# The spread row of the recurrent branch as three rounded parts, behind the score products

### What is the reference?

```python
b = jnp.cumsum(fc, axis=-1)
dmat = b[..., :, None] - b[..., None, :] + ic[..., None, :]
dmat = jnp.where(causal, dmat, -jnp.inf)
m_t = jnp.maximum(m_inter, jnp.max(dmat, axis=-1))
scores = jnp.einsum('bhtd,bhsd->bhts', qc, kc) * jnp.exp(dmat - m_t[..., None])
```

### What was edited?

A second tile of three rounded parts, `ml_term`, is zeroed beside `term` and filled from row 7 by five VectorE instructions, each behind a semaphore of the one before; they stand between the end of the row arithmetic and the five that fill `term`. Parts lie at partitions 0, 32 and 64; `pick` has ones there for the head. The spread product of a head becomes one float32r product over 72 rows, and it goes behind the two score products instead of ahead of them.

```diff
+        ml_term = ffa[0][:, 2, :]
+        TERMS = 64 + FXH
...
             none = ident[:, 0:1]
-            nc.vector.tensor_scalar(term, none.broadcast_to([P, S]), 0.0, None, ALU.mult)
+            for rows in (term, ml_term):
+                nc.vector.tensor_scalar(rows, none.broadcast_to([P, S]), 0.0, None, ALU.mult)
...
                                            op0=ALU.mult, op1=ALU.subtract).then_inc(rows_done, 1)
+            ve.wait_ge(rows_done, 3)
+            nc.vector.tensor_copy(ml_term[0:FXH, :], row[:, 7, :]).then_inc(ml_term_part, 1)
+            ve.wait_ge(ml_term_part, 1)
+            less_hi(row[:, 7, :], row[:, 7, :], ml_term[0:FXH, :]).then_inc(ml_term_part, 1)
+            ve.wait_ge(ml_term_part, 2)
+            nc.vector.tensor_copy(ml_term[32:32 + FXH, :], row[:, 7, :]).then_inc(ml_term_part, 1)
+            ve.wait_ge(ml_term_part, 3)
+            nc.vector.tensor_copy(row[:, 6, :], ml_term[32:32 + FXH, :].bitcast(F32)).then_inc(ml_term_part, 1)
+            ve.wait_ge(ml_term_part, 4)
+            nc.vector.tensor_tensor(ml_term[64:64 + FXH, :], row[:, 7, :], row[:, 6, :],
+                                    ALU.subtract).then_inc(ml_term_part, 1)
             nc.vector.tensor_copy(term[0:FXH, :], row[:, 0, :]).then_inc(term_part, 1)
...
-            def all_rows(i):
-
-                return ident[0:FXH, i:i + 1].broadcast_to([FXH, P])
-
             def mlstm_score(i):
                 if i >= 2:
                     te.wait_ge(ml_weight, i - 1)
                 s, m = bank[2 * (i % 2)], bank[1 + 2 * (i % 2)]
-                mm(m[:, 0:S], all_rows(i), row[:, 7, :], start=True, stop=True)
                 mm(s[:, 0:S], v[:, 4 + i, 0:P], v[:, i, :], start=True, stop=True)
-                mm(s[:, S:3 * P], v[:, 4 + i, P:S], v[:, i, P:S], start=True, stop=True).then_inc(ml_score, 1)
+                mm(s[:, S:3 * P], v[:, 4 + i, P:S], v[:, i, P:S], start=True, stop=True)
+                te.wait_ge(ml_term_part, 5)
+                mm(m[:, 0:S], pick[0:TERMS, i:i + 1].broadcast_to([TERMS, P]), ml_term[0:TERMS, :],
+                   start=True, stop=True).then_inc(ml_score, 1)
```

More of the change, by code:

```diff
@@ L337, in build_kernel @@
         term_part = sem("term_part")
+        ml_term_part = sem("ml_term_part")
         cols_turned = sem("cols_turned")
@@ L2565, in _ @@
             now = [None, None]
-            TERMS = 64 + FXH
             def fx_scores(j):
```

### What does the profiler show before the change?

One profiled execution on the slowest core, in us unless ns is written; L12 is line 12 of the kernel. 1 busy time (PEld: TensorE's weight loads), 2 busy tenths in 40 slices (PEclk: granted clock), 3 DMA queues, 4 the chain that ended last, 5 costly groups with the idle time before them and its releaser, 6 DMA issues.

```text
span 1035.2 us, 15770 instructions
## 1 busy us (share of the span) xinstructions
PE 1017.5 (98%) x6374; PEld 872.3 (84%) x6374; DVE 714.2 (69%) x1123; ACT 540.3 (52%) x846; POOL 91.7 (9%) x143
## 2 busy tenths in 40 slices
PE   8998999999999999999999999999999999999997
PEld 8976888888889957888888889999779988888885
DVE  5998866666667696657766678748756457656654
ACT  6336545455454596555545553545655445444442
POOL 4000390000010131000000021000000000000000
PEclk9999999999999999999999999999999999999999
DMA  9983656666636404755766646554245345665631
GB/s 267 250 203 103 200 176 194 203 198 179 200 82 212 156 1 123 224 163 169 219 202 183 202 133 216 173 163 164 82 163 178 107 148 177 191 204 176 201 125 41
DMA packets 189327, 174.71 MB, mean 169 GB/s; under 512 B 13028, under 2 KB 164708, under 8 KB 189255
## 3 DMA queue, kind: packets, MB, share of 16 engines
q1 hardware_dynamic: 187280, 169.67, 54.2%
q10 hardware_dynamic: 1398, 3.12, 0.9%
q0 software_dynamic: 576, 0.92, 0.3%
HBM read 171.76 MB, written 1.93 MB: 168 GB/s over the span
## 4 chain that ended last, share of the span: by engine, by line
PE 88%; DVE 6%; ACT 4%; issue 1%; POOL 0%; DMA 0%; ACTq 0%; POOLq 0%; DVEq 0%
PE bank L1982 15%; PE bank L1984 15%; PE bank L1983 15%; PE bank L2050 11%; PE bank L2054 11%; PE bank L2053 5%; PE bank L2051 5%; DVE split_lo L1167 2%; PE bank L2234 2%; DVE xn L1184 1%; ACT xn L740 1%; PE bank L2434 1%; DVE v L1685 1%; PE bank L2006 1%; PE bank L2650 1%
## 5 line engine op out<-in xcount | busy, mean ns | idle before, releaser
L1167 DVE TENSOR_TENSOR split_lo<-raw,split_hi 128x2048 fp32r<-128x2048 f32 (+1 forms) x159 | 356.5, 2247 | 140.7 <-ACT split_hi L700 140.4
L700 ACT ACTIVATE split_hi<-raw 128x2048 fp32r<-128x2048 f32 (+1 forms) x159 | 297.5, 1874 | 88.7 <-PE bank L1984 82.2
L2050 PE MATMUL bank<-xn,split_hi 128*128 128x512 f32 x480 | 190.5, 397 | 0.7 <-DVE xn L1184 0.7
L2054 PE MATMUL bank<-xn,split_hi 128*128 128x512 f32 x480 | 189.9, 396 | 0.0
L1982 PE MATMUL bank<-xn,split_hi 128*128 128x256 f32 (+2 forms) x496 | 143.1, 289 | 2.3 <-DVE xn L1184 1.6
L1983 PE MATMUL bank<-xn,split_hi 128*128 128x256 f32 (+2 forms) x496 | 140.2, 283 | 0.0
L1984 PE MATMUL bank<-xn,split_lo 128*128 128x256 f32 (+2 forms) x496 | 140.1, 283 | 0.0
L2053 PE MATMUL bank<-xn,split_lo 128*128 128x256 f32 x480 | 133.6, 278 | 0.0
L2051 PE MATMUL bank<-xn,split_lo 128*128 128x256 f32 x480 | 133.2, 277 | 0.0
L1982 PE MATMUL bank<-split_hi,ffa_hi 128*128 128x512 f32 x320 | 124.9, 390 | 0.0
L1984 PE MATMUL bank<-split_hi,ffa_lo 128*128 128x512 f32 x320 | 124.5, 389 | 0.0
(11 more groups left out here) (344 smaller groups left out, 1342.2 us busy)
## 6 DMA issues: line engine op xcount, KB each, us to landing
raw<-in_ffn_w_in SPq DMA_DIRECT2D x88, 512.0 KB, 5.1
raw<-in_w_ff SPq DMA_DIRECT2D x32, 1024.0 KB, 5.5
raw<-in_ffn_w_out SPq DMA_DIRECT2D x22, 1024.0 KB, 5.0
raw<-in_w_in SPq DMA_DIRECT2D x14, 1024.0 KB, 5.2
raw<-in_w_xkv SPq DMA_DIRECT2D x8, 1024.0 KB, 5.4
raw<-in_a_pw_w SPq DMA_DIRECT2D x12, 512.0 KB, 7.3
raw<-in_a_pw_w SPq DMA_DIRECT2D x4, 1024.0 KB, 9.7
raw<-in_b_w_in SPq DMA_DIRECT2D x4, 1024.0 KB, 5.9
```

The lines of the kernel that those rows point to most:

```text
L700: nc.scalar.activation(split_slot[m % SPLITS][0][:, 0:n], raw[c % RAWS][:, 0:n], ACT.Copy).then_inc(split_hi, 1)
L1167: return nc.vector.tensor_tensor(dst, src, hi.bitcast(F32), ALU.subtract)
L2050: mm(whole, hi, xn_both[:, :, kt, :], start=kt == 0, stop=False)
L2054: x = mm(whole, hi, xn_both[:, :, kt, :], start=False, stop=kt == KT - 1)
```

### How long did it take before?

| | before |
|---|---|
| median of 3 runs | 1037.17 us (1036.7 to 1037.73) |
| the profiled execution | 1036.92 us, span 1035.2 us |
| PE (TensorE) busy | 1017.5 us, 98% of the span |
| DVE (VectorE) busy | 714.2 us, 69% |
| ACT (ScalarE) busy | 540.3 us, 52% |
| chain that ended last | PE 88%, DVE 6%, ACT 4% |

### Faster or slower?

About level: a run takes 0.23% more time than it did.

The kernel after takes 1039.76 us (median of 15 runs, 1038.41 to 1041.16), the kernel before 1037.54 us in the 15 runs beside and ahead of them: ratio 1.0023, 95% interval 1.0016 to 1.0029. It is slower by 2.2 us, twice the forecast of 1.1 us, and the median lies above the range I gave.

What follows compares the result with a forecast made beforehand. TensorE, busy for 98% of the span, was taken as the bound. A split about 1.84 us later, less 0.82 us from heads 2 and 3, plus some 0.1 us at the term scores, gave +1.1 us: 1038.3 us, range 1036.9 to 1039.3.

Steps and rivals of the forecast that it cites:

- forecast of 1.1 us: Whole kernel: slower by 1.1 us, to 1038.3 us; chance 0.84 of staying within 0.2%, 0.12 of slower.
- the split as the constraint: Fourth key chunk: TensorE already waits 0.22 us for VectorE's split, and that wait ends about 1.84 us later.
- the new steps cost about as much as the old five: VectorE, ahead of the term's five instructions: five more small ones in sequence, about 1.84 us again.
- the gain of heads 0 and 1: Spread products ahead of the fourth key chunk: 0.82 us saved, which only makes TensorE's wait for the split longer.
- the chunk behind the wait: Fourth key chunk: only the wait in front ending about 1.84 us later was counted, no change in the chunk's length.
- what heads 2 and 3 give back: Spread products behind the wait for the split: 0.82 us comes back, leaving TensorE about 1.0 us late.
- The extra zeroing: VectorE, far ahead of the new steps: the zeroing lies where VectorE has slack, no cost put in the sum.
- further 0.1 us of wait of the term scores: Term scores, waiting for the fourth weighting: with VectorE 1.84 us late, that wait adds some 0.1 us.
- another way to a loss: New VectorE chain runs longer than the old, nothing comes back behind it: about 1039.5 us; slower overall had chance 0.12.

### Why was the prediction right in its cause and wrong in its size?

**The main cause** of the 2.2 us is that five small VectorE steps, 1.84 us together, were put in front of a split that TensorE already waited for (a split is VectorE's subtraction that makes the low part of a weight chunk; this one belongs to the fourth key chunk, which stands between heads 1 and 2). The weight load's wait for it grew from 0.22 to 3.20 us: 1.96 us because the split came later, the rest because heads 0 and 1 were done sooner. The kernel before with these steps alone, its old product kept, took 1040.26 us against 1037.36 us; the whole change, with the five like steps that fill `term` taken out of the way of the split, took 1037.34 us.

**Right: the split as the constraint.** I said that the new steps cost about as much as the old five, that they move the split by 1.84 us, and that the gain of heads 0 and 1 only makes TensorE's wait longer. The new steps took 1.84 us. With the new product alone, no step added, the fourth key chunk started just as late as before (5.44 us behind the last scan of the gate rows).

**Wrong: the chunk behind the wait was taken to last as long as before.** This is the step that failed. My sum knew idle time only as lost time. Behind 3.01 us of idle the granted clock was 0.51 for 3.2 us, the 1.2 GHz level, and the 48 products of the chunk took 7.38 us and not 6.02: 1.36 us more. With the wait filled by 22 products whose result nobody reads the clock stayed at 1.00 and the chunk took 6.02 us. The Trainium skill, "TensorE: Matmul & The Clock Gate", section "What's actually happening", has 1.2 GHz as the level of an idle array and 2.4 GHz as that of a busy one; this trace agrees, with 0.51 behind the idle and 1.00 from 721.2 us on.

**Mis-sized: what heads 2 and 3 give back.** Their shorter products come behind the wait and make up for part of it. I put that at 0.82 us; it was 1.40 us. The new product takes 0.12 us on the chain where I took 0.21 us, and the first score product of a head fell from 0.63 to 0.43 us, which I had not looked at: before, it stood right behind the float32 spread product.

**Small terms left out.** A wait for the end of the row arithmetic stands in front of the new steps: the first of them starts 711.96 - 711.51 = 0.45 us behind the start of the instruction before it, where the term's first step had started 0.33 us behind the same instruction (711.31 - 710.98). So the wait costs 0.12 us:

```profile
710.98 0.41 DVE L1757 SCALAR_TENSOR_TENSOR scaled<-scaled 8x256 f32<-8x256 f32 x1
711.31 0.28 DVE L1759 CAST ffa_hi<-scaled 8x256 fp32r<-8x256 f32 x1
```

before, and after

```profile
711.51 0.41 DVE L1761 SCALAR_TENSOR_TENSOR scaled<-scaled 8x256 f32<-8x256 f32 x1
711.96 0.28 DVE L1764 CAST ffa_hi<-scaled 8x256 fp32r<-8x256 f32 x1
```

The Trainium skill, "VectorE: DVE Perf Modes", section "The DRAIN you can't avoid", found that a semaphore behind each of eight copies cost nothing extra; for this pair of instructions the measurement, 0.12 us, decides.

The extra zeroing, which I took to be in slack, lies in front of another split that TensorE waits for: that wait went from 0.54 to 0.66 us, so about 0.1 us was lost there. From a small fill just ahead of the zeroing to the last scan of the gate rows, the three kernels that have it take 58.85 or 58.86 us and the three without it 58.75 or 58.76 us. The two waits, before and after:

```profile
655.98 0.19 PEld L1982 LDWEIGHTS bank<-xn,split_hi 128*128 128x128 f32 x1 [0.54 <-DVE split_lo L1167]
```

```profile
656.53 0.19 PEld L1997 LDWEIGHTS bank<-xn,split_hi 128*128 128x128 f32 x1 [0.66 <-DVE split_lo L1170]
```

**The sum, mended:** 1.84 + 0.12 + 0.1 + 1.36 - 1.40 = 2.0 us, against 2.2 us between the medians, whose interval is 1.7 to 3.0 us. My further 0.1 us of wait of the term scores (the forgetting attention's first products) for the fourth weighting did not appear, because the slow chunk made TensorE later than that weighting (it ended at 730.32 us, the term scores began at 731.01). That the measured time lies near the 1039.5 us that I gave for another way to a loss is chance: there the new VectorE chain ran longer than the old one and nothing came back, and here it took the same 1.84 us and 1.40 us came back.

**How much is the clock's.** Not 1.36 us. With the wait filled, the term scores came only 0.64 us earlier, since the same five steps also delay what VectorE does behind the split: the first product of the next weight chunk then waits 0.62 us for VectorE's copy of the first head's result, and the term scores 0.1 us for the weighting of the fourth head. Without the fall of the clock the change would still lose about 1.3 us (19.78 - 18.50 us, counted from the last scan of the gate rows). So of the loss behind the scan, 1.92 us, about two thirds are the delay of VectorE's chain and one third is the clock. That the 1.3 us are near my 1.1 us is in part luck: heads 2 and 3 gave back 0.6 us more than I took, and the two waits on VectorE took 0.7 us where I had put 0.1.

**Why the shorter product could not win here.** The shorter products save TensorE 1.1 us in heads 0 and 1 together and 1.40 us in heads 2 and 3. With the product alone the kernel came 0.67 us earlier to the term scores (1036.41 us, ratio 0.9992, 0.9983 to 1.0001): the 1.1 us go into the wait for the split, and half of the 1.40 us into the waits behind the heads, 0.62 us for VectorE's copy of the first head's result and 0.1 us for the fourth weighting. VectorE's chain, with the ScalarE steps that it waits for, bounds this stage, although TensorE is busy for 98% of the span.

### What carries over to other kernels?

A share of 98% does not say that TensorE bounds a stage: a weight load that waits 0.22 us for a split says that the split does, and a step put in front of it moves TensorE by its whole length: here 1.84 us of steps and the 0.12 us wait before them moved the chunk by 1.96 us. Before adding small VectorE steps, look for a place where that engine waits for another: with five such steps moved to where VectorE waited 1.24 us for ScalarE, the loss was gone, though not all of their cost. And price a longer wait of TensorE twice, once for the idle and once for the slow stretch that can follow it.

### What I had not expected of the hardware

The clock fell behind rather short waits in an otherwise full stream: 1.99 us of idle were followed by 3 us at 0.50, and 3.01 us by 3.2 us at 0.51, while behind 1.15 and 1.17 us it stayed at 1.00. The score product behind the float32 spread product over 8 rows was slow too: it took 0.63 us on the chain there, and 0.43 us with the spread product gone from in front of it. Whether the 8 rows or the format does it, no run separates.
